# Forgetting attention on one core: the place of the value rounds within their steps

## The diff under test

In steps 2, 3 and 4 of a pair the value round stood behind the first two fills left in the step; now all fills of the step come first, and the value round is the last thing in it, directly followed by the turns of the next step. The order on the other engines is unchanged.

```diff
                     fill_pe(pe, FOX_FILL, FOX_FILL_UNITS, s, at_, m)
                     at_ = m
                     fox_turn_pe(pe, n, 2)
+                fill_pe(pe, FOX_FILL, FOX_FILL_UNITS, s, at_, fill)
                 if p < 4 and t in (2, 3, 4):
-                    m = min(at_ + 2, fill)
-                    fill_pe(pe, FOX_FILL, FOX_FILL_UNITS, s, at_, m)
-                    at_ = m
                     v_round_pe(pe, p, t - 2)
-                fill_pe(pe, FOX_FILL, FOX_FILL_UNITS, s, at_, fill)
                 if p < 4 and t in (5, 6, 7):
                     k_round_pe(pe, p, t - 5)
```

## What the kernel has to compute

```python
def fox_attend(q, k_pre, v_pre, lf_pre, k, v, lf):
    ...
        s = jnp.einsum('bqhd,bkhd->bhqk', q_blk, k_all).astype(jnp.float32) * scale
        bias = jnp.transpose(cq_blk, (0, 2, 1))[:, :, :, None] - c_k
        mask = key_frame[None, :] <= qi[:, None]
        s = jnp.where(mask[None, None], s + bias, -jnp.inf)
        p = jax.nn.softmax(s, axis=-1).astype(v_all.dtype)
        return jnp.einsum('bhqk,bkhd->bqhd', p, v_all)
```

## The kernel as it stood

| what | value |
|---|---|
| median time | 1669.53 us |
| the profiled execution's own time | 1671.1 us |
| its span in the trace | 1669.3 us |
| TensorE busy in the span | 1645.3 us (99%) |
| VectorE, ScalarE busy in the span | 65%, 46% |
| TensorE busy from 75 to 367 us (the attention) | 292.00 of 292.00 us |
| VectorE, ScalarE busy from 75 to 367 us | 177.53, 225.54 us |
| granted TensorE clock from 75 to 367 us | 1.00 |

### Its profile

The page is one execution under the profiler, slowest core; times in us unless marked ns, Lnnn a source line. Parts: engine busy times, 40 slices in busy tenths (PEclk is TensorE's granted clock), DMA queues, the critical chain, the costliest instruction groups (busy, mean ns, idle before and its releaser), DMA issues.

```text
span 1669.3 us, 27414 instructions
## 1 busy us (share of the span) xinstructions
PE 1645.3 (99%) x9540; PEld 1490.1 (89%) x9540; DVE 1082.8 (65%) x2322; ACT 775.0 (46%) x1630; POOL 310.8 (19%) x438
## 2 busy tenths in 40 slices
PE   8999999999999999999999999999999999999998
PEld 8999999999999988889988998888888788888886
DVE  7566666545999533464445597778887668774744
ACT  6487787865778533341234333222222334343521
POOL 1311211125332222234523130000000000000242
PEclk9999999999999999999999999999999999999999
DMA  5221212322222455564334332343443764444641
GB/s 188 77 61 50 70 47 59 88 89 57 67 69 62 162 170 168 171 203 148 132 126 125 115 108 85 129 144 130 144 144 126 240 213 116 126 150 128 190 164 76
DMA packets 164314, 205.34 MB, mean 123 GB/s; under 512 B 16152, under 2 KB 113240, under 8 KB 164208
## 3 DMA queue, kind: packets, MB, share of 16 engines
q1 hardware_dynamic: 164208, 203.97, 38.1%
HBM read 144.85 MB, written 57.28 MB: 121 GB/s over the span
## 4 chain that ended last, share of the span: by engine, by line
PE 82%; DVE 8%; issue 3%; DMA 2%; ACT 2%; POOL 2%; SPq 0%; DVEq 0%; POOLq 0%; ACTq 0%
PE gb L530 8%; PE gb L2341 5%; PE sc L3224 5%; PE gb L3224 5%; PE gb L2876 4%; PE gb L2712 4%; PE sc L2876 4%; PE tp L3224 4%; PE tp L2876 4%; PE gb L971 4%; PE gb L972 3%; PE gb L973 3%; PE tp L838 3%; PE sc L2500 3%; PE tp L2500 3%
## 5 line engine op out<-in xcount | busy, mean ns | idle before, releaser
L971 PE MATMUL gb<-Xh,wh 128*128 128x384 f32 (+1 forms) x504 | 175.9, 349 | 0.0
L501 POOL TENSOR_TENSOR wl<-raw,wh 128x256 fp32r<-128x256 f32 x168 | 125.3, 779 | 267.4 <-ACT wh L486 175.3
L972 PE MATMUL gb<-Xh,wl 128*128 128x384 f32 (+1 forms) x504 | 170.8, 339 | 0.0
L973 PE MATMUL gb<-Xl,wh 128*128 128x384 f32 (+1 forms) x504 | 170.7, 339 | 0.0
L3348 POOL TENSOR_TENSOR wl<-raw,wh 128x1024 fp32r<-128x1024 f32 x2 | 5.3, 2634 | 561.1 <-ACT wh L3339 561.1
L530 PE MATMUL gb<-Xh,wh 128*128 128x384 f32 (+1 forms) x288 | 103.9, 361 | 0.0
L530 PE MATMUL gb<-Xh,wl 128*128 128x384 f32 (+1 forms) x288 | 97.4, 338 | 0.0
L530 PE MATMUL gb<-Xl,wh 128*128 128x384 f32 (+1 forms) x288 | 97.3, 338 | 0.0
L971 PEld LDWEIGHTS gb<-Xh,wh 128*128 128x128 f32 x504 | 94.8, 188 | 0.4
L972 PEld LDWEIGHTS gb<-Xh,wl 128*128 128x128 f32 x504 | 95.0, 188 | 0.0
L973 PEld LDWEIGHTS gb<-Xl,wh 128*128 128x128 f32 x504 | 94.8, 188 | 0.0
(11 more groups left out here) (569 smaller groups left out, 4779.9 us busy)
## 6 DMA issues: line engine op xcount, KB each, us to landing
zr<-u_scr SPq DMA_DIRECT2D x91, 256.0 KB, 3.0
raw<-in_w_in SPq DMA_DIRECT2D x70, 256.0 KB, 3.3
u_scr<-ustore SPq DMA_DIRECT2D x26, 576.0 KB, 3.7
u_scr<-ustore SPq DMA_DIRECT2D x13, 768.0 KB, 3.2
sig_scr<-sig SPq DMA_DIRECT2D x16, 576.0 KB, 3.1
raw<-in_w_up SPq DMA_DIRECT2D x36, 256.0 KB, 4.4
kc<-in_cache_fox_k SPq DMA_DIRECT2D x8, 1024.0 KB, 5.7
vc<-in_cache_fox_v SPq DMA_DIRECT2D x8, 1024.0 KB, 7.8
```

What stands on the lines that cost most here:

```text
L501: nc.gpsimd.tensor_tensor(wl[U.slot][:, q], raw[U.slot][:, q], wh[U.slot][:, q].bitcast(F32), ALU.subtract).then_inc(w_lo if x == 3 else w ...
L971: nc.tensor.matmul(bank[:, 0:x1 - x0], wh[U.slot][:, ws], Xh3[:, k, x0:x1], start=(k == 0), stop=False)
L972: nc.tensor.matmul(bank[:, 0:x1 - x0], wl[U.slot][:, ws], Xh3[:, k, x0:x1], start=False, stop=False)
L973: last = nc.tensor.matmul(bank[:, 0:x1 - x0], wh[U.slot][:, ws], Xl3[:, k, x0:x1], start=False, stop=(k == KT - 1))
```

## Measured

Change in run time: +0.20%.

| | before | after |
|---|---|---|
| median time | 1669.70 us (1668.62 to 1670.76, 11 runs) | 1672.57 us (1671.47 to 1673.90, 11 runs) |
| ratio | | 1.0020, 95% interval 1.0012 to 1.0028 |
| profiled execution's time, its span | 1671.1, 1669.3 us | 1673.25, 1671.4 us |
| TensorE busy from 75 to 370 us | 295.00 us | 293.61 us |

A forecast was written before the change was run, and what follows sets the result against it. TensorE was taken to bound the kernel where the change acts; 0.0 us saved over twelve rounds and some 0.6 us of waits led to a forecast of 1670.0 us, range 1668.2 to 1671.8 us.

The forecast's parts named there:

- TensorE bounds the attention: From 75 to 367 us TensorE is busy 292.00 of 292.00 us; only cheaper matmuls or waits of TensorE change the time.
- the new place saves 0.00 us per round: A transpose round costs 0.43 us between fills and 0.43 us ahead of turns; saving 0.0 us for twelve rounds.
- the copies' delay, put at 1.08 us: On ScalarE and VectorE, value-round copies come two fills later, 1.08 us, delaying the next item's reciprocal and scaling.
- its margin of 1.05 us: In the second pair, scaling ends at 156.99 us and its turns start at 158.04 us; the delay eats this 1.05 us.
- the sum of the loss: TensorE waits expected at the turns that need the scaling: 0 to 0.3 us, once per pair, some 0.6 us in all.
- The way to a slower end that was named: Delay piles up over three steps, twelve rounds at about 0.35 us: 4.2 us, 1673.7 us; slower by over 0.2%: chance 0.06.

## Afterwards

### Why the prediction was wrong

The main cause of the measured outcome: the first of each pair's three value rounds is turned 1.0 us later, ScalarE and VectorE, which copy it out in a high and a low part, stand in program order waiting for it, and behind it the low part of the next item's turned softmax comes 1.0 us late to the value product that reads it (in the second pair VectorE ended it at 159.46 us instead of 157.96, of which 0.47 us is the shift of the whole stretch). TensorE waits 0.80 us there in three of the four pairs, 2.4 us of a loss of 2.9 us. With the first round alone moved the kernel took 1672.59 us, 2.6 us more than before; with the second and third alone moved 1670.01 us, no difference; and with the whole change kept and only the first round's copies taken one place later on ScalarE and VectorE 1670.42 us, 0.13 us over the kernel before. With the whole change kept and two instructions of VectorE put in another order, the late round still in front, it took 1675.11 us: the wait went from the value product to a turn one step later, and grew to 1.10 us.

Point by point:

- That TensorE bounds the attention, so that only dearer matmuls or waits of TensorE can move the time, was right. The loss is seen there as waits, and the count of matmuls stays at 9540.
- That the new place saves 0.00 us per round was right. It came from two stretches of one trace, 0.43 us for a round between fills and 0.43 us ahead of turns. After the change a round ahead of turns again takes 154.49 - 154.06 = 0.43 us, and with eight rounds alone moved, the second and third of each pair, the time stayed where it was (1670.01 us against 1669.97).
- That the copies' delay, put at 1.08 us, would hold back the next scaling (in the second pair that of item 18) and just use up its margin of 1.05 us was right. The scaling came at 157.86 instead of 156.36 us, of which 0.47 us is the whole stretch's shift: 1.03 us. The turns behind it started some 0.05 us late.
- The step that failed is the sum of the loss, "0 to 0.3 us, once per pair, some 0.6 us in all" (with 1669.53 us before, 1670.1 us; 1670.0 was written). It took the one consumer that stands first behind the scaling, and stopped there. The value product 0.35 us further on reads the low part of another item's turn, which VectorE makes behind the same late round. Its margin was already in the trace of the kernel before: it ended at 157.96 us, the weight load started at 158.37 us, 0.41 us later. Where the load waits, after the change, it follows that part by 0.17 us (159.46 to 159.63), so 0.24 us were left. 1.03 - 0.24 = 0.79 us; 0.80 us was measured, three times. With the first round alone moved, and by one fill instead of two, half the delay, 0.29 us was measured.
- The way to a slower end that was named, a delay piling up over all three steps at 0.35 us a round to 1673.7 us, had the sign and came near the time by luck, for the mechanism was another. Most of the loss sits at one product per pair and belongs to one round of three.

In the first pair the same wait is small. Its margin before the change was 0.88 us (the low part ended at 85.14 us, the load started at 86.19, less the 0.17), against 0.24 in the second pair, and 1.03 - 0.88 = 0.15 us; 0.17 us was measured, as the time from the turns to the value product grew from 0.35 to 0.52 us. Most of the greater margin is that no value product runs in step 2 of the first pair, so that VectorE has no result to add there: from the value round's low part to the reciprocal took 1.20 us (82.15 to 83.35) in the first pair and 1.76 us (154.40 to 156.16) in the second.

Smaller steps, 0.4 us in all, come behind the three waits. With the change a turn's second round waits 0.2 us there for VectorE to empty its bank, but with the second and third rounds alone moved nearly as much was lost inside the attention (0.37 us) without such a wait in the profile; which part of the steps belongs to it is open. The median moved by 2.9 us, while in the two profiled executions TensorE took 3.1 us longer through the attention; that difference is within what single executions scatter (1671.47 to 1673.90 us).

The Trainium skill, on its page "PSUM — Partial Sum Buffer" (Engine vs sequencer instructions), says that the queues of ScalarE and VectorE are strict first-in, first-out. The traces agree: with the change the reciprocal of item 18 ran at 157.66 us behind a round for which VectorE idled 2.75 us, and at 153.89 us once that round's copies stood behind it.

The Trainium skill, on its page "Perfetto Trace Analysis" (Optimization Strategy), says that the same gap repeating on the engine that should be saturated can mean that SBUF or PSUM has no room for the next tile. Here the profile shows TensorE idle for the same 0.46 us ahead of a value product three times, and this closed with the buffers unchanged, by the order of the copies alone; so in this kernel the repetition pointed to a place in the order.

### What to carry to other kernels

When an instruction of the busiest engine moves later, list everything that the helper engines do behind it in program order, and for each the first reader on the busy engine; the smallest margin among them sets the loss, not that of the nearest reader. A margin is the end of the part that is read to the start of its reader, less the usual gap between the two. Here, in two doses of delay and with two margins, what went beyond the margin was paid in full; and a consumer's order that is not moved along with its producer can turn a neutral move into a loss.

### What was not expected of the hardware

Taking a round of transposes from between two fills and joining it to the turns neither cost nor saved more than a few hundredths of a microsecond: eight rounds moved so shifted the median by 0.04 us (ratio between 0.9992 and 1.0010), and in the trace TensorE lost 0.37 us inside the attention, 0.05 us a round. And the list of TensorE's waits showed 1.4 us of idle time where the starts of the matmuls show 2.4 us lost, because the profile models where transposes end; the starts are the better measure of a short wait.
